# The last expert's gate and up products moved up, the double norm by pieces, and the state space quarters in another order

## The edit

Three stages are edited. Expert 31's gate and up products are issued behind those of expert 29 instead of behind the down product of expert 30, and its turned result has a tile of its own (`hTl`); one load of the next layer now waits for the down product before the last. The multiplication with the final gain and both sums of squares of the double norm go by pieces of 512 columns, behind each add of the last scatter, and both sums are ScalarE's. In the state space layer each quarter's projection is followed at once by its input product, all near and far products come behind all four quarters, the product `hsin` is VectorE's instead of GpSimd's, and `latest` has four buffers instead of two.

```diff
-        latest = [by_part(spare_[:, 2 + i, :]) for i in range(2)]
+        latest = [by_part(spare_[:, 2 + i, :]) for i in range(2)] + \
+            [by_part(hT[:, 4 + 2 * i:6 + 2 * i, :].rearrange("p a b -> p (a b)")) for i in range(2)]
...
+        hTl = sb("hTl", [P, 4, QUART], stack=ffn)
...
-            load("a1", a["att_w_in_2"][1], down_read, N_E1)
+            load("a1", a["att_w_in_2"][1], down_read, N_E1 - 1)
             load("a2", a["att_w_in_2"][2])
             load("p0", a["att_w_out_2"][0])
-            load("p1", a["att_w_out_2"][1])
+            load("p1", a["att_w_out_2"][1], down_read, N_E1)
...
-                for e in range(N_E1):
+                for e in range(N_E1 - 2):
                     g, j = e // 4, e % 4
                     hidden(e)
...
-                    turn_hidden(e)
+                    if e == N_E1 - 3:
+                        hidden(N_E1 - 1)
+                    turn_hidden(e, e + 1)
                     down_proj(e)
+                hidden(N_E1 - 2)
+                turn_hidden(N_E1 - 1, N_E1 - 1)
+                turn_hidden(N_E1 - 2, N_E1)
+                down_proj(N_E1 - 2)
+                down_proj(N_E1 - 1)
                 scatter(m.groups - 1)
...
-            s5_u(0)
-            s5_u(1)
-            s5_in(0)
-            s5_u(2)
-            s5_in(1)
-            s5_u(3)
-            s5_in(2)
-            s5_near(0)
-            s5_out(0)
-            s5_in(3)
-            for jj in range(1, 4):
+            for jj in range(4):
+                s5_u(jj)
+                s5_in(jj)
+            for jj in range(4):
                 s5_near(jj)
                 s5_out(jj)
...
-            act.wait_ge(half_done, 1)
+            f(st[:, 94:95], cst("ones")[:, 0:1], ACT.Sqrt)
+            scaled = hact[:, :, :, :].rearrange("p t a b -> p t (a b)")
             for t in range(TT):
-                f(xgT[:, t, :, :].rearrange("p a b -> p (a b)"), x_sb[:, t, :], ACT.Square,
-                  accum_out=st[:, t:t + 1]).then_inc(half_squares, 1)
+                unread = xgT[:, t, :, :].rearrange("p a b -> p (a b)")
+                for c in range(2):
+                    cols = slice(c * 512, c * 512 + 512)
+                    act.wait_ge(half_scaled, 2 * t + c + 1)
+                    f(unread[:, cols], x_sb[:, t, cols], ACT.Square, accum_out=st[:, 2 * t + c:2 * t + c + 1])
+                    ins = f(xn[:, t, cols], scaled[:, t, cols], ACT.Square,
+                            accum_out=st[:, 80 + 2 * t + c:81 + 2 * t + c])
+                ins.then_inc(half_squares, 1)
...
-            for jj in range(4):
-                pool.wait_ge(s5_scanned, jj + 1)
-                if jj:
-                    pool.wait_ge(s5_state, jj)
-                nc.gpsimd.tensor_tensor(hsin, scanned, rot[:, 1, 4 * jj:4 * jj + 4, :].unsqueeze(1).to_broadcast(
-                    [P, 2, 4, NSTEP]), ALU.mult).then_inc(s5_hsin, 1)
...
                         tt(o, b[:, :], o, ALU.add).then_inc(ring.emptied, 1)
+                        if g == m.groups - 1:
+                            ring.landed(dve, ring.at["z", g] + j)
+                            half_scale(t, c)
...
+                    if e == N_E1 - 3:
+                        both_halves(N_E1 - 1, N_E1 - 1)
+                    if e == N_E1 - 2:
+                        both_halves(e, N_E1)
+                        hidden_turned(N_E1 - 1)
+                        product(e, N_E1)
+                    if e < N_E1 - 1:
+                        hidden_turned(e)
+                    if e == N_E1 - 3:
+                        product(N_E1 - 1, N_E1 - 1)
...
+            def half_scale(t, c):
+
+                cols = slice(c * 512, c * 512 + 512)
+                tt(scaled[:, t, cols], x_sb[:, t, cols], row("lnf")[:, cols], ALU.mult).then_inc(half_scaled, 1)
...
-            def sum_half_squares(t):
-
-                do(tt(scaled[:, t, :], x_sb[:, t, :], row("lnf"), ALU.mult))
-                own(vec.tensor_tensor_reduce(out=xn[:, t, :], in0=scaled[:, t, :], in1=scaled[:, t, :],
-                                             scale=1.0 / D, scalar=0.0, op0=ALU.mult, op1=ALU.add,
-                                             accum_out=st[:, 2 + t:3 + t]))
+            dve.wait_ge(half_scaled, 4)
...
-            sum_half_squares(0)
             half_means(0)
-            sum_half_squares(1)
-            half_scale(0)
+            half_norm(0)
             half_means(1)
             turned("att", 0, 0)
-            half_scale(1)
+            half_norm(1)
...
-                dve.sem_inc(s5_scanned, 1)
                 own(tt(hcos, scanned, turns(0, jj), ALU.mult))
+                own(tt(hsin, scanned, turns(1, jj), ALU.mult))
...
-            for jj in range(5):
-                if jj < 4:
-                    s5_inputs(jj)
-                if jj:
-                    s5_states(jj - 1)
-                    dve.wait_ge(s5_state, jj)
-                if jj < 4:
-                    s5_scan(jj)
+            for jj in range(4):
+                s5_inputs(jj)
+                s5_scan(jj)
+                s5_states(jj)
+                dve.wait_ge(s5_state, jj + 1)
```

More of the change, by code:

```diff
@@ L392, in block_kernel @@
         rooted = sem("rooted")
-        half_done, half_squares = sem("half_done"), sem("half_squares")
+        half_scaled, half_squares = sem("half_scaled"), sem("half_squares")
         normed = sem("normed")
@@ L443, in block_kernel @@
         s5_lagged = sem("s5_lagged")
-        s5_scanned = sem("s5_scanned")
-        s5_hsin = sem("s5_hsin")
         s5_state = sem("s5_state")
@@ L656, in __init__ @@
                     g, j = e // 4, e % 4
-                    stages.append((("hid", e), 1))
+                    if e < N_E1 - 1:
+                        stages.append((("hid", e), 1))
                     if j == 0 and g:
@@ L663, in __init__ @@
                         stages.append((("x", g + 1), 2))
-                    stages += [(("hT", e), 1), (("y", e), 1)]
+                    if e == N_E1 - 3:
+                        stages.append((("hid", N_E1 - 1), 1))
+                    if e == N_E1 - 2:
+                        stages.append((("hT", N_E1 - 1), 1))
+                    if e < N_E1 - 1:
+                        stages.append((("hT", e), 1))
+                    stages.append((("y", e), 1))
                 stages.append((("z", self.groups - 1), 4))
@@ L1610, in hidden, with turn_hidden @@
                     last.then_inc(ring.filled, 1)
-                def turn_hidden(e):
-                    pe.wait_ge(m.hid_ready, e + 1)
+                def turn_hidden(e, n):
+                    pe.wait_ge(m.hid_ready, n)
                     o = ring.claim(pe, ring.at["hT", e])
@@ L1628, in down_proj @@
                             f = q + 2 * (i // 2)
-                            last = mm(o[QUART * i:QUART * i + QUART, :], hTq[:, f, :],
+                            last = mm(o[QUART * i:QUART * i + QUART, :], (hTq if e < N_E1 - 1 else hTl)[:, f, :],
                                       w[:, f, (i % 2) * 512:(i % 2) * 512 + 512], q == 0, q == 1)
@@ L1901, in s5_out @@
                             last = mm(b[o:o + 32, step * NSTEP + 1:step * NSTEP + NSTEP],
-                                      cL[:, 4 * jj + q, k, step + 1, :], latest[jj % 2][:, k, q, 0:NSTEP - 1],
+                                      cL[:, 4 * jj + q, k, step + 1, :], latest[jj][:, k, q, 0:NSTEP - 1],
                                       False, step == STEP - 1 and k == 1)
                 last.then_inc(V.filled, 1)
-            s5_u(0)
-            s5_u(1)
-            s5_in(0)
-            s5_u(2)
-            s5_in(1)
-            s5_u(3)
-            s5_in(2)
-            s5_near(0)
-            s5_out(0)
-            s5_in(3)
-            for jj in range(1, 4):
+            for jj in range(4):
+                s5_u(jj)
+                s5_in(jj)
+            for jj in range(4):
                 s5_near(jj)
@@ L2120, in quads, with hid @@
                 m, ring = quads1, quads1.ring
-                for e in range(N_E1):
+                def hid(e, n, before):
                     b = ring.take(act, ring.at["hid", e])
@@ L2124, in quads @@
                     act.sem_inc(gu_read, 1)
-                    if e:
-                        ring.landed(act, ring.at["hid", e - 1])
+                    if before is not None:
+                        ring.landed(act, ring.at["hid", before])
                     f(part[:, 0, :], b[2 * QUART:CAP, :], ACT.Copy).then_inc(m.hid_copied, 1)
-                    act.wait_ge(m.gate_sum, e + 1)
+                    act.wait_ge(m.gate_sum, n)
                     f(sgx[0:QUART, :], gq[:, :], ACT.Silu).then_inc(m.silu, 1)
+                for e in range(N_E1):
+                    if e < N_E1 - 2:
+                        hid(e, e + 1, e - 1 if e else None)
+                    if e == N_E1 - 3:
+                        hid(N_E1 - 1, N_E1 - 1, N_E1 - 3)
+                    if e == N_E1 - 2:
```

(72 more changed lines are left out.)

## The program it belongs to

```python
def hier_moe(h, ...):                      # 32 experts, D_EXPERT = 512, two per token
    def expert_block(args):
        xb, e = args
        return (jax.nn.silu(xb @ w_gate[e]) * (xb @ w_up[e])) @ w_down[e]
    ...
def first_block(x, ...):
    ...
    x = x + hier_moe(rmsnorm(x, ln2_w[l]), ...)
    return rmsnorm(x, ln_f_w)              # first norm of the double norm
def _attention_layer(x, norm_g, w_in, ...):
    h = _rms_norm(x, norm_g) @ w_in        # second norm of the double norm
    ...
def _s5_layer(x, norm_g, w_in, ...):
    u = (_rms_norm(x, norm_g) @ w_in).astype(jnp.float32)
    ...
    bu_re = jnp.einsum('bsgc,gnc->bsgn', ug, bb_re)
    bu_im = jnp.einsum('bsgc,gnc->bsgn', ug, bb_im)
    _, _, h_re, h_im = lax.associative_scan(_complex_affine_combine, (lam_re, lam_im, bu_re, bu_im), axis=1)
    y = einsum('bsgn,gcn->bsgc', h_re, c_re) - einsum('bsgn,gcn->bsgc', h_im, c_im)
    y = jax.nn.gelu(y.reshape(b, s, SSM_WIDTH) + d_skip * u)
    z = y @ w_glu
    return x + z[..., :D_MODEL] * jax.nn.sigmoid(z[..., D_MODEL:])
```

## Where the time went without the edit

| what | number |
|---|---|
| time, median of three runs | 2165.9 us |
| profiled execution, its own time | 2166.14 us |
| its span | 2164.1 us |
| TensorE busy / VectorE / ScalarE / GpSimd | 1927.5 / 709.2 / 271.0 / 59.7 us |
| mean granted clock of TensorE | 0.942 |
| 745 to 755 us: granted clock, DMA | 0.67, 315 GB/s |
| 755 to 761 us: granted clock, DMA | 0.53, 0 GB/s |
| 761 to 768 us: granted clock | 0.97 |
| 768 to 779 us: granted clock | 0.71 |
| 791 to 811 us: granted clock, TensorE busy | 0.90, 20.00 us |
| 1252 to 1262 us: granted clock | 1.00 |
| 1268 to 1274 us: granted clock | 0.61 |
| 1274 to 1281 us: granted clock, TensorE busy | 0.61, 6.32 us |
| 1281 to 1306 us: granted clock, TensorE busy | 1.00, 25.00 us |

### One profiled run, no edit

How to read it: one execution, slowest core, us unless ns; L and a number is a source line. 1 busy time by engine, 2 the same in 40 slices (tenths; PEclk the granted TensorE clock), 3 DMA queues, 4 the chain that set the end, 5 groups by cost and what they waited for, 6 DMA issues and landing times.

```text
span 2164.1 us, 29677 instructions
## 1 busy us (share of the span) xinstructions
PE 1927.5 (89%) x12966; PEld 1003.7 (46%) x12966; DVE 709.2 (33%) x1420; ACT 271.0 (13%) x467; POOL 59.7 (3%) x40
## 2 busy tenths in 40 slices
PE   7999977666667679799999998999999999999998
PEld 5789842222222136476776665334333433333332
DVE  3585553323333346521526353001011112121112
ACT  2241111111111112601000011000000000000000
POOL 0034100000000000000000000000000000000000
PEclk9999988888887779999999998999999999999999
DMA  6301279999999962044433105999999999999997
GB/s 232 119 7 42 65 305 430 430 430 431 430 431 430 391 250 117 1 191 164 155 124 150 78 2 231 430 431 431 430 431 430 430 426 422 430 430 428 428 430 306
DMA packets 51574, 646.44 MB, mean 299 GB/s; under 512 B 8273, under 2 KB 10577, under 8 KB 12657
## 3 DMA queue, kind: packets, MB, share of 16 engines
q1 hardware_dynamic: 51440, 644.48, 70.8%
HBM read 643.41 MB, written 1.05 MB: 298 GB/s over the span
## 4 chain that ended last, share of the span: by engine, by line
PE 76%; DMA 13%; DVE 6%; issue 3%; ACT 1%; SPq 0%; DVEq 0%; ACTq 0%
PE low L868 39%; PE high L868 35%; DMA slot<-in_moe_w_up 12%; PE low L1500 1%; DVE xn L2360 1%; DVE hact L2360 1%; PE low L877 1%; ACT hact L1948 0%; DVE sg L2360 0%; DVE hT L2360 0%; DVE Rf L2620 0%; DVE xn L2364 0%; DMA x_sb<-in_x 0%; DVE xn L2401 0%; PE high L1039 0%
## 5 line engine op out<-in xcount | busy, mean ns | idle before, releaser
L868 PE MATMUL low<-slot,xgh 128*64 128x512 f32 x1120 | 256.9, 601 | 8.5 <-DMA slot<-in_moe_w_up 7.7
L868 PE MATMUL high<-slot,hTs 128*64 128x512 f32 (+2 forms) x1232 | 253.5, 596 | 0.6 <-DVE hTs L2950 0.6
L868 PE MATMUL high<-slot,xgT 128*32 128x512 f32 (+1 forms) x1488 | 219.5, 642 | 30.7 <-issue 22.9
L868 PE MATMUL low<-hT,slot 128*128 128x256 f32 x960 | 210.8, 381 | 1.8 <-DVE hT L2360 1.8
L868 PE MATMUL low<-slot,xgT 128*32 128x512 f32 (+2 forms) x880 | 180.6, 684 | 35.5 <-issue 18.8
L868 PEld LDWEIGHTS low<-hT,slot 128*128 128x128 f32 x960 | 183.2, 191 | 30.2 <-issue 2.9
L868 PEld LDWEIGHTS high<-slot,hTs 128*64 128x64 f32 (+2 forms) x1232 | 80.4, 132 | 166.4 <-issue 166.4
L868 PEld LDWEIGHTS high<-slot,xgT 128*32 128x32 f32 (+1 forms) x1488 | 68.6, 123 | 181.5 <-issue 181.4
L868 PEld LDWEIGHTS low<-slot,xgh 128*64 128x64 f32 x1120 | 77.3, 137 | 152.2 <-issue 145.7
L868 PEld LDWEIGHTS low<-slot,xgT 128*32 128x32 f32 (+2 forms) x880 | 57.5, 141 | 147.6 <-issue 143.7
L868 PE MATMUL high<-slot,hT 128*128 128x512 f32 (+1 forms) x224 | 101.2, 605 | 1.4 <-ACT hT L1948 1.4
(11 more groups left out here) (434 smaller groups left out, 1864.8 us busy)
## 6 DMA issues: line engine op xcount, KB each, us to landing
slot<-in_moe_w_down SPq DMA_DIRECT2D x88, 2048.0 KB, 19.2
slot<-in_moe_w_up SPq DMA_DIRECT2D x88, 2048.0 KB, 18.4
slot<-in_moe_w_gate SPq DMA_DIRECT2D x88, 2048.0 KB, 15.4
slot<-in_dffn_w_gate SPq DMA_DIRECT2D x7, 2048.0 KB, 8.2
slot<-in_dffn_w_up SPq DMA_DIRECT2D x7, 2048.0 KB, 12.9
slot<-in_dffn_w_down SPq DMA_DIRECT2D x7, 2048.0 KB, 8.5
slot<-in_w_in_tiles SPq DMA_DIRECT2D x6, 2048.0 KB, 8.3
slot<-in_att_w_in SPq DMA_DIRECT2D x3, 2048.0 KB, 11.9
```

Source lines behind the costliest of these rows:

```text
L868: return nc.tensor.matmul(o, l, r, start=start, stop=stop)
```

## Expected

The prediction took the kernel to be bound by a single chain, through TensorE in most stages. Savings of 8.3 (experts), 3 (norm) and 4.6 (state space) sum to 15.9 us, giving 2150 us, 2144 to 2158 eight times in ten.

## Measured

The kernel now needs 0.87% less time.

The changed kernel took 2148.6 us, the kernel before 2166.2 us (medians of four runs each). One of the four runs of the changed kernel took 10898.6 us at a granted clock of 1.00, for which nothing measured gives a cause: it counts in the median and not in the ratio, and the other three took 2143.8, 2146.2 and 2151.0 us, median 2146.2. The ratio of the means is 0.9913, 95% interval 0.9889 to 0.9936, which is 18.8 us less (13.9 to 24.0). The profiled execution is the fastest of the three. It spans 2142.1 us, 22.0 less than the one before.

What follows compares the result with a forecast made beforehand.

Steps and rivals of the forecast that it cites:

- Experts: End of expert stage: expert 31's products moved into a wait for weights, 8.6 us less, 0.3 back for a VectorE copy.
- Double norm: Last add to second half's turning: scaling hides between adds, sums go to ScalarE; second half's norm 3 us earlier.
- State space: State space quarters: TensorE the limit at 6.2 us each, 2 us less; first output products at full clock, another 2.6.
- That VectorE is quicker without GpSimd beside it: State space quarters: VectorE needs 5.6 us a quarter without GpSimd beside it, so is ready before TensorE.
- The rival, a clock that stays low behind the stages and gives all back: Projections behind the norm go from 20.00 to 36 us, time 2166; output products likewise, 2182; no separate chance given.
- That the parts add: Whole kernel: each edit acts where the TensorE chain has gaps, so savings add: 8.3 + 3 + 4.6 = 15.9 us.

## Afterwards

### Why the prediction was right, and where a term was not

The forecast was 2150 us, 2144 to 2158, faster by over 0.2% with a chance of 0.92; measured were 2148.6 us against 2166.2. The time fell in the range with one term 4.6 us too small in the profile, and with the reason of another only in part right. The main cause is the move of the last expert's gate and up products out of the stretch behind the last weights: alone it took 11.0 us (7.6 to 14.7) off the kernel, of 18.8 (13.9 to 24.0) for the whole, and in the trace the last scatter starts at 760.52 us instead of 773.20.

**Experts, forecast 8.3 us: the mechanism right, the size off, by the clock.** The prediction subtracted the time from the start of expert 31's products to its down product (8.6 us), gave back 0.3 for a copy, and took the rest of the stretch to run as it had. From the start of expert 30's products to the last scatter the kernel before takes 28.42 us, the changed one 15.51: 12.9 less. The missed part is that TensorE's granted clock was 1.00, its 2.4 GHz level, instead of near 0.57 through expert 30's products, which took 3.64 instead of 6.47 us, and for part of the down products. When one order on VectorE was turned round in the changed kernel, so that TensorE had one wait of 4.25 us for the weights rather than two of 2.37 and 2.36, those products took 6.50 us and the stretch 19.40. By this pair of profiles 9.0 us are the order, near the forecast, and 3.9 the clock; both profiles with the full move and without that turn took 15.51 us. The split is no finer than the old order's own spread: in two other profiles of it, with edits elsewhere only, the stretch took 27.92 and 26.11 us, so against these the order is worth 8.5 and 6.7. The same products issued additionally in the old order, ahead of one wait of 4.99 us, didn't hold the clock (6.19 us). TensorE: Matmul & The Clock Gate, section HAM oscillation — how this bites in real kernels, in the Trainium skill tells of a TensorE that waits for transfers between bursts and starts the next burst at the low clock; the trace agrees with it (4.25 us idle, then 6.50 us). What decides at shorter waits stays open: with the extra products issued in two blocks in the old order, the last wait was 2.46 us and the clock fell 1.3 us into the products. And the 3.9 us are shown in profiles alone; the timed runs of the changed kernel (2143.8 to 2151.0 us) and of the one with the single wait (2147.6 to 2149.8) overlap.

**Double norm, forecast 3 us: the size right, one step not quite.** By pieces, the adds and scalings of VectorE interleave and ScalarE sums beside them. ScalarE ends 2.9 us behind the start of the last add (766.79 to 769.67), as forecast. But the scalings don't hide wholly between the adds, as the prediction had it: the last add starts 6.27 us behind the scatter's start instead of 5.43. So 3.6 us are won behind it (7.20 us to the turning of the second half instead of 10.79) and 0.8 given back ahead of it. From the last scatter to that turning pass 13.47 us instead of 16.22, 2.8 less, and 3.1 with this part alone. That kernel took 5.0 us less (3.0 to 7.1); its profile gains 3.6 us more in the state space stage, which it doesn't touch.

**State space, forecast 2 us plus 2.6 by the clock: the sum near in this pair of profiles (5.0), the split and the reason right only in part.** TensorE is the limit as forecast: a quarter costs 6.14 us (forecast 6.2), and VectorE, with the product `hsin` its own (5.5 us of work a quarter, forecast 5.6), is done at 1250.4 us, before TensorE's last far product at 1253.0. The gain there was 2.6 us to the first output products and 2.4 in them. But what the prediction put on the clock it made a property of the new order. In the old order the clock fell in two profiles (6.08 and 6.14 us for eight output products) and held in three others (3.70) whose edits are in other stages. The order is worth 1.45 us at an equal clock (34.81 us against 36.26 to the first output products); the remaining 3.6 us are won only against profiles in which the clock falls, though in all three profiles of the new order it held.

**That VectorE is quicker without GpSimd beside it** was used and is borne out: the product took 1.80 us with GpSimd's beside it, and with GpSimd out of it `hsin` and that product take 0.69 each on VectorE. SBUF — State Buffer, section Who interferes with whom, in the Trainium skill says that a VectorE instruction with two SBUF inputs contends with a GpSimd instruction that reads SBUF; these two did. Beside each other in the kernel before, and after:

```profile
1250.11 1.26 POOL L2350 TENSOR_TENSOR dense_part<-dense_part,rot 128x512 f32<-128x512 f32 x1 [1027.29 <-DVEq L3546]
1250.12 1.80 DVE L2360 TENSOR_TENSOR xn<-dense_part,rot 128x512 f32<-128x512 f32 x1
```

```profile
1229.88 0.69 DVE L2376 TENSOR_TENSOR xn<-dense_part,rot 128x512 f32<-128x512 f32 x1
1230.49 0.69 DVE L2376 TENSOR_TENSOR dense_part<-dense_part,rot 128x512 f32<-128x512 f32 x1
```

**The rival, a clock that stays low behind the stages and gives all back**, didn't come. The projections behind the norm took 18.86 us against 19.84, and the 0.2 us given back at the end are small beside the gains. One price of this rival doesn't come out of its rows: 25.00 us of products at a clock of 1.00 become 50 at 0.5, so with the output products slow as well it would be 2191 us and not 2182.

**That the parts add** holds within the timing: alone they gave 11.0, 5.0 and 4.3 us, 20.3 together, against 18.8 (13.9 to 24.0). With intervals this wide that is agreement, not proof. Two kernels that only issue expert 31's 32 products an additional time, and take nothing off the chain, took 3.9 us (1.9 to 6.1) and 5.6 us (3.0 to 8.0) less than the kernel before. That is as much as the norm and the state space part gave alone, so the timed runs don't show these two; the traces of their stages do. Only the experts' part (11.0 us) is larger. The pair of profiles gives 22.0 us, 6.1 over the forecast of 15.9, and 4.6 of these are the experts' term (12.9 for 8.3); the timed gain of 18.8 lies between the two.

### What to carry to other kernels

Take work that needs no late data out of the stretch behind the last transfer, and put it where TensorE waits for that transfer: here this alone was worth 11.0 us of 2166. Reckon such a move twice, by the waits and by the clock of what follows, and look in the trace at how the waits are parted: taking one copy on VectorE earlier, itself not on the chain, cost 3.9 us in the stretch behind it in the one profile of it. And before an edit is credited with a few microseconds, look at stages that it doesn't touch in the same profile, and time a kernel whose edit takes nothing off the chain: here two such kernels came out 3.9 and 5.6 us faster.

### What the runs showed of the hardware that was not expected

The same instructions behind the same work get another clock from one profile to the next. The profiles are of different kernels, one of each, so whether executions of one kernel differ in this very stage isn't shown; the mean granted clock of 25 runs of the kernel before went from 0.937 to 0.946. Expert 0's 32 products, which no edit touches, on the chain of the kernel before and of the one in which expert 31's products are issued an additional time in the old order:

```profile
317.53 3.69 PE low L868 x32
```

```profile
320.08 6.61 PE low L870 x32
```

In eight profiles they took 3.7 us five times, 5.38 twice and 6.61 once. They start 2.6 us later in the second kernel and take 2.9 us longer. Behind them the next weights are asked for, so the whole stream of transfers starts later, at 321.27 us in the kernel before and at 326.75 in the other:

```profile
321.27 0.33 SPq L772 DMA_DIRECT2D slot<-in_moe_w_gate  x1
```

```profile
326.75 0.33 SPq L774 DMA_DIRECT2D slot<-in_moe_w_gate  x1
```

The stage behind it is bound by transfers at 430 GB/s and never makes this up: from that issue to expert 30's products pass 423.5 us and 424.1. So one profiled span can carry 5.5 us from ahead of the stage that the edit touches. The second kernel's profiled run took 2168.6 us and its nine others 2160.1 to 2164.0, so most of its runs are unlikely to have carried them. TensorE: Matmul & The Clock Gate, section What's actually happening, in the Trainium skill calls the number of slow products run-variable; these rows are in keeping with it, and show that a slower start can cost more than a part of the change brings.
